# The last output of the last projection in two token parts of 96 and 192, with token tile 2 normed and stored during the second

## The chip, the core and the metric

One NeuronCore of a Trainium2 chip runs the whole program. The metric is device time in microseconds (us) of one execution; the kernel before has a median of 1068.4 us in 3 runs (1067.88 to 1070.52). TensorE is called PE here, and PEld its loads of weights; VectorE is DVE, ScalarE ACT, GpSimd POOL, and SP is the engine that issues most transfers.

## The reference

One decoder layer for 512 prompt tokens and 64 sample tokens. The change lies in its last line, and in what turns that line's result into output rows:

```python
h = layer_norm(ALPHA * x + mix @ lw['w_o'], lw['ln1_w'], lw['ln1_b'])
ff_gate, ff_up = jnp.split(h @ lw['w_ffn_in'], 2, axis=-1)
y = layer_norm(ALPHA * h + (jax.nn.silu(ff_gate) * ff_up) @ lw['w_ffn_out'], lw['ln2_w'], lw['ln2_b'])
```

D_MODEL is 1024, D_FF is 2816, so `w_ffn_out` is 2816 x 1024. The norm needs mean and variance over all 1024 channels of a token before anything of that token can be written.

## The kernel before, in words

Activations lie with channels on the 128 partitions and tokens along the free dimension: 576 tokens (T), held in two halves of 288 (TH). A product of a projection is computed with operands split in a high and a low part (x = hi + lo, both in the rounded f32 type F32R): for each 128 x 128 block of weights there are three matmuls, `w_hi`·`x_lo` (L867), `w_lo`·`x_hi` (L868) and `w_hi`·`x_hi` (L869), and every one of them loads its 128 x 128 weights itself. An output of the last projection, `("y", c, half)`, is channel tile c (of 8) for one half: 22 blocks of k, so 66 matmuls of 288 columns, into one PSUM bank.

Weights arrive in units of up to 8 blocks. For each unit ACT makes the high part (`w_hi_out`, L1526) and DVE the low part (`w_lo_out`, L782); PE waits for both before the unit's first matmul (`lo_split`). An output has units of 8, 8 and 6 blocks. Outputs come in the order of `halves_order(Y_TAIL)`; the very last is `("y", 5, 1)`, the one before it `("y", 6, 1)`. When PE has finished an output, DVE forms ALPHA·h + y: L1961 puts the two parts of h together, L1964 multiplies and adds the bank, and L1967 signals `y_ready`.

The tail of the program turns the result so that tokens lie on partitions. Tokens are cut in five tiles: 0 to 3 have 128 tokens, tile 4 has the 64 sample tokens. Tile 2 is tokens 256 to 383 and so straddles the two halves (the second half begins at 288). `turn_y` (L893) transposes one 128 x 128 block for each channel tile into two banks (`y_banks`). Then per tile t: `y_stats` (L2408 twice, L2411) gives mean and variance on DVE, ACT takes the square root (L1887), `y_norm` on DVE makes the reciprocal (L2417), the shift (L2419) and, for channels 0 to 511, two operations with the rows of ln2's weight and bias (L2428, L2431). For tiles 0, 1, 2 and 4 (`Y_SHARED`) the channels 512 to 1023 go by ACT (L1896) and POOL (L1493, L1495); tile 3's go by DVE as well. SP stores each half of a tile (L1330, L1335).

PE does the transposes of the seven ready channel tiles between blocks of the last two outputs (`Y_TURNS`): those of tiles 0 and 1 in `("y", 6, 1)`, those of tiles 2, 3 and 4 before blocks 8, 12 and 16 of `("y", 5, 1)`. Channel tile 5's own transposes follow when it is complete (`y_last`), and only then DVE can finish the statistics of tiles 2, 3 and 4 and norm them, in that order. The order on every engine is written out by hand in `schedule()` (L421 to L425), and each engine executes its part of it strictly in that order.

Of the kernel before, what the change touches and what calls it, by code (L numbers as in the profile page):

```python
# [23 lines left out]
ALU = mybir.AluOpType  # L24
# [3 lines left out]
P = 128  # L28
D = 1024
KT = D // P  # L30
SEQ, NB, NS = 512, 8, 8
T = SEQ + NB * NS
# [63 lines left out]


Y_LATE = (2, 3, 4)
Y_EARLY_C = [c for c in range(KT) if c != Y_TAIL]
Y_TURNS = {(("y", KT - 2, 1), 8): (0, range(KT)), (("y", KT - 2, 1), 12): (1, range(KT)),  # L100
           (("y", Y_TAIL, 1), 8): (2, Y_EARLY_C), (("y", Y_TAIL, 1), 12): (3, Y_EARLY_C),
# [131 lines left out]
def schedule():  # L233
# [187 lines left out]
    six, five = taken(("y", KT - 2, 1)), taken(("y", Y_TAIL, 1))  # L421
    steps += six[:2] + [("y_stats", 0, 0), ("y_stats", 0, 1)] + six[2:4] + [("y_stats", 1, 0), ("y_stats", 1, 1)]
    steps += [("y_norm", 0), six[-1]] + six[4:-1] + [("y_norm", 1)] + five[:-1]
    steps += [("y_stats", t, 0) for t in Y_LATE] + five[-1:]
    steps += [("y_last",)] + [("y_stats", t, 1) for t in Y_LATE] + [("y_norm", t) for t in Y_LATE]  # L425
    return steps, number, beside, beside_keys


# [22 lines left out]
def build_decoder_layer(nc, a, outs_):  # L451
    ctx = ExitStack()
    with ctx:
# [9 lines left out]
        def sem(name):  # L463
            return ctx.enter_context(nc.semaphore(name))
# [178 lines left out]
            sem(n) for n in ("rms_sq", "rms_sum", "rms_rstd", "branch_split"))  # L643
        mix_split, y_ready, mean_ready, centered, squared, var_ready, ln_rstd = (
            sem(n) for n in ("mix_split", "y_ready", "mean_ready", "centered", "squared", "var_ready", "ln_rstd"))
        ln_scaled, ln_hi = sem("ln_scaled"), sem("ln_hi")
        y_turned = [sem(f"y_turned{i}") for i in range(2)]
        rows_in, x_whole, y_var, y_std, y_shift = (sem(n) for n in ("rows_in", "x_whole", "y_var", "y_std", "y_shift"))
# [43 lines left out]
        def main_bank(key):  # L692
            return OUT_NO[key] % MAIN_BANKS
# [3 lines left out]
        def out_saved(eng, key):  # L697

            bank, count = bank_use[("out",) + key]
            eng.wait_ge(bank_free[bank], count)  # L700
# [7 lines left out]
        def hi_of_unit(u):  # L708
            return WH[u % NHI] if u < UNIT2 else WH2[(u - UNIT2) % NHI]
# [33 lines left out]
        def f32(ap):  # L743
            return ap.bitcast(F32)
# [81 lines left out]
        def _(pe):  # L826
# [11 lines left out]
            def main(key):  # L838
                kind, idx, half = key
                if kind == "y" and idx in Y_PAIRED:  # L840
                    if half == 0:
                        main_pair(idx)
                    return
                bank = take(main_bank(key), "out", *key)
                if kind == "mem":
                    saved(pe, "memx", 1, 0)
                    saved(pe, "memx", 1, 1)
                elif kind[:2] != "up" and kind not in ("o", "fg", "fu", "y"):
                    pe.wait_ge(x_lo_done, 5 if half else 3)
                parts = OUTS[key]  # L850
                n = MEM if kind == "mem" else TH
                for i, (u, tile, k) in enumerate(parts):
                    if (key, i) in Y_TURNS:
                        turn_y(*Y_TURNS[key, i])
                    if first_use[u] == (key, i):
                        pe.wait_ge(w_hi, u + 1)
                        lo_split(pe, u)

                    if kind == "fg" and idx == 0:
                        pe.wait_ge(ln_lo[half], k + 1)  # L860
                    elif kind[:2] == "up" and idx == 0:
                        pe.wait_ge(branch_split, 4 * int(kind[2]) + k + 1)
                    elif kind == "o" and idx == 0:
                        pe.wait_ge(mix_split, 2 * k + half + 1)
                    hi, lo = moving(key, k)
                    wh, wl = hi_of_unit(u)[:, tile, :], lo_of_unit(u)[:, tile, :]
                    pe.matmul(bank[:, 0:n], wh, lo, start=(i == 0), stop=False)  # L867
                    pe.matmul(bank[:, 0:n], wl, hi, start=False, stop=False)  # L868
                    mm = pe.matmul(bank[:, 0:n], wh, hi, start=False, stop=(i == len(parts) - 1))  # L869
                    if last_use[u] == (key, i) and u in inner_no:  # L870
                        mm.then_inc(w_used, 1)
                    if i == len(parts) - 1:
                        mm.then_inc(out_ready, 1)
                    if key in BESIDE_KEYS:
                        sample_keys(*BESIDE_KEYS[key], i)
                    if key in BESIDE:
                        if BESIDE[key][0] == "ms":
                            sample_values(BESIDE[key], KT * half + i)
                        else:
                            sample_state_out(BESIDE[key], i, len(parts))  # L880
# [3 lines left out]
            def turn_y(t, tiles):  # L884

                t0, n = TOKENS[t]
                for c in tiles:
                    j = c // 4
                    for half in range(2):
                        if t0 < TH * half + TH and t0 + n > TH * half:  # L890
                            pe.wait_ge(y_ready, Y_NO[2, half, c])
                    bank = BANK[y_banks[t][j]] if y_parts[t][j] else take(y_banks[t][j], "yT", t, j)
                    mm = pe.transpose(bank[0:n, P * (c % 4):P * (c % 4) + P], Y[2][:, c, t0:t0 + n], IDENT[:])  # L893
                    y_parts[t][j] += 1
                    if y_parts[t][j] == 4:
                        mm.then_inc(y_turned[j], 1)

            def main_pair(c):

# [301 lines left out]
            for s in SCHEDULE:  # L1201
# [49 lines left out]
                elif what == "wk":  # L1251
                    pe.wait_ge(cache_in, 32)
                    for i in range(2):
                        bank = take(T0_ + i, "cacheT", i)
                        for k in range(4):
                            mm = pe.transpose(bank[:, P * k:P * k + P], KC[:, 4 * i + k, :], IDENT[:])
                    mm.then_inc(cacheT_ready, 1)
                elif what == "Q":
                    (hgrn_pairs if rest[0] == "h" else scores)(rest)
                elif what == "B" and rest[0] != "h":  # L1260
                    turn_probs(rest)
                elif what == "turn_values":
                    turn_values(rest)
                elif what == "C" and rest[0] != "ms":
                    (hgrn_out if rest[0] == "h" else values)(rest)
                elif what == "product":
                    pair_product(*rest)
                elif what == "rms_sum":
                    h = rest[0]
                    for half in range(2):  # L1270
                        pe.wait_ge(rms_sq, 2 * h + half + 1)
                        bank = take((V_, T1_)[half], "rms", h, half)
                        pe.matmul(bank[:, 0:TH], ONES[:], RSQ[:, 2 * (h % 2) + half, :], start=True,
                                  stop=True).then_inc(rms_sum, 1)
                elif what == "mean" and rest[-1]:

                    ln, half, c, _, _ = rest
                    bank = take(MEAN_BANK[half], "mean", ln, half)
                    pe.wait_ge(tiles_summed, SUM_NO[ln, half])
                    pe.matmul(bank[:, 0:TH], ONES[:], EX[half][:], start=True, stop=False)  # L1280
                    pe.wait_ge(y_ready, Y_NO[ln, half, c])
                    pe.matmul(bank[:, 0:TH], ONES[:], Y[ln][:, c, half * TH:half * TH + TH], start=False,
                              stop=True)\
                        .then_inc(mean_ready, 1)
                elif what == "var":
                    ln, half = rest
                    bank = take(T0_, "var", ln, half)
                    for c in range(KT):
                        pe.wait_ge(squared, 16 * (ln - 1) + 8 * half + c + 1)
                        mm = pe.matmul(bank[:, 0:TH], ONES[:], SQR[:, c, :], start=(c == 0), stop=(c == KT - 1))  # L1290
                    mm.then_inc(var_ready, 1)
                elif what == "y_last":
                    for t in Y_LATE:
                        turn_y(t, [Y_TAIL])


# [604 lines left out]
        def _(dve):  # L1901
# [10 lines left out]
            def main(key):  # L1912
# [45 lines left out]
                elif kind == "y":  # L1958

                    y = Y[2][:, idx, cols]  # L1960
                    dve.tensor_tensor(y, f32(XL[:, idx, cols]), f32(XH[:, idx, cols]), ALU.add).then_inc(x_whole, 1)  # L1961
                    dve.wait_ge(out_ready, OUT_NO[key] + 1)
                    dve.wait_ge(x_whole, Y_NO[2, half, idx] - 2 * KT)
                    dve.scalar_tensor_tensor(out=y, in0=y, scalar=ALPHA, in1=bank, op0=ALU.mult, op1=ALU.add)\  # L1964
# [256 lines left out]
            for s in SCHEDULE:  # L2221
# [167 lines left out]
                elif what == "norm":  # L2389
# [11 lines left out]
                    if ln == 1:  # L2401
                        norm_lo(half, KT - 2)
                        norm_lo(half, KT - 1)
                elif what == "y_stats":
                    t, j = rest
                    n = TOKENS[t][1]
# [79 lines left out]
```

## Time and profile before

| what | us |
|---|---|
| median of 3 runs | 1068.4 |
| the profiled execution | 1068.13 |
| its span, first to last instruction | 1066.3 |
| last matmul of the last output starts, from the span's start | 1050.05 |
| from DVE's addition of it (1050.37) to the end of the span | 15.9 |

The profile is of one execution. Its span is what the rows below count in; 1.8 us of the device time lie around it. Rows give start and length in us, then engine, line, operation, `out<-in`, the tile's shape, and in brackets how long the engine had idled and for whom. A matmul's length is modelled and overlaps the next one's, so what counts is the distance between starts. "x7" is seven instructions merged into a row. A matmul of plain f32 operands appears as two instructions, a transpose or a split one (F32R) as one; the profile prints both types as f32.

### The profile page before, as it was taken

The numbers are of one execution on the slowest core, as the hardware profiler recorded it, in microseconds if no ns is written. First come the engines' busy times: TensorE is split into PE (matmuls) and PEld (weight loads), VectorE is DVE, ScalarE is ACT, GpSimd is POOL, SyncE is SP. The second block draws the span as 40 slices with busy tenths as digits, with TensorE's granted clock in tenths as the row PEclk, the third lists the DMA queues.
The fourth block names the chain that finished last, engine by engine and source line by source line (L and its number), as shares of the span: only waits on it lengthen the run. The fifth ranks groups of instructions, "written<-read, shape, count | busy, mean of one in ns | idle before, by whom it ended". The sixth has DMA issues, their size and how long they took to land.

```text
span 1066.3 us, 20893 instructions
## 1 busy us (share of the span) xinstructions
PE 1016.2 (95%) x8482; PEld 976.3 (92%) x8482; DVE 698.5 (66%) x1148; ACT 451.9 (42%) x869; POOL 161.3 (15%) x242
## 2 busy tenths in 40 slices
PE   6799999999999999999999999799999999999994
PEld 5799888988999998889999988799999999999993
DVE  5932566446778789746555676888888886632446
ACT  3633555543445554225222355545555455311221
POOL 2612000012065454510000220000000000000004
PEclk9999999999999999999999999999999999999997
DMA  9447221236322222442222434024233242323432
GB/s 278 97 130 237 60 58 43 60 98 200 99 80 62 61 61 73 118 118 80 80 80 80 144 114 119 20 82 117 81 100 98 80 118 77 114 71 94 134 99 90
DMA packets 167454, 106.73 MB, mean 100 GB/s; under 512 B 12072, under 2 KB 161248, under 8 KB 167344
## 3 DMA queue, kind: packets, MB, share of 16 engines
q1 hardware_dynamic: 161584, 85.01, 28.0%
q0 software_dynamic: 5120, 18.03, 5.3%
q10 hardware_dynamic: 656, 2.36, 0.6%
q8 instruction: 68, 1.11, 0.4%
q14 instruction: 26, 0.21, 0.1%
HBM read 99.42 MB, written 6.95 MB: 100 GB/s over the span
## 4 chain that ended last, share of the span: by engine, by line
PE 77%; DVE 12%; ACT 3%; issue 3%; DMA 3%; POOL 1%; SPq 0%; DVEq 0%; POOLq 0%; ACTq 0%
PE bank L867 13%; PE bank L868 12%; PE bank L869 12%; PE bank L960 7%; PE bank L962 7%; PE bank L963 7%; PE bank L917 3%; PE bank L915 3%; PE bank L916 3%; DMA w_raw<-in_w_mem_kv 2%; DMA sample_state<-in_state_in 1%; ACT w_hi L1526 1%; DVE decay_q L2174 1%; ACT probs L1575 1%; PE bank L983 1%
## 5 line engine op out<-in xcount | busy, mean ns | idle before, releaser
L867 PE MATMUL bank<-x_lo,w_hi 128*128 128x288 f32 x864 | 263.0, 304 | 2.3 <-DVE x_lo L2077 1.9
L868 PE MATMUL bank<-x_hi,w_lo 128*128 128x288 f32 x864 | 254.4, 294 | 0.0
L869 PE MATMUL bank<-x_hi,w_hi 128*128 128x288 f32 x864 | 254.3, 294 | 0.0
L867 PEld LDWEIGHTS bank<-x_lo,w_hi 128*128 128x128 f32 x864 | 162.7, 188 | 11.0 <-issue 8.1
L868 PEld LDWEIGHTS bank<-x_hi,w_lo 128*128 128x128 f32 x864 | 162.3, 188 | 0.1
L869 PEld LDWEIGHTS bank<-x_hi,w_hi 128*128 128x128 f32 x864 | 162.0, 188 | 0.0
L782 DVE TENSOR_TENSOR w_lo<-w_raw,w_hi 128x1024 fp32r<-128x1024 f32 x82 | 102.4, 1251 | 63.8 <-ACT w_hi L1526 63.6
L1526 ACT ACTIVATE w_hi<-w_raw 128x1024 fp32r<-128x1024 f32 x88 | 92.6, 1054 | 67.2 <-PE bank L869 42.0
L960 PE MATMUL bank<-x_sum_lo,pair_hi 128*128 128x288 f32 x320 | 95.1, 297 | 6.3 <-DVE hidden L1956 2.6
L963 PE MATMUL bank<-x_sum_hi,pair_hi 128*128 128x288 f32 x320 | 94.8, 296 | 0.0
L782 DVE TENSOR_TENSOR w_lo_out<-w_raw_out,w_hi_out 128x1024 fp32r<-128x1024 f32 (+1 forms) x30 | 35.2, 1177 | 70.1 <-ACT w_hi_out L1526 69.9
L917 PE MATMUL bank<-hidden_hi,w_hi_out 128*128 128x288 f32 x264 | 77.8, 295 | 0.0
L915 PE MATMUL bank<-hidden_lo,w_hi_out 128*128 128x288 f32 x264 | 77.8, 295 | 0.0
L916 PE MATMUL bank<-hidden_hi,w_lo_out 128*128 128x288 f32 x264 | 77.7, 294 | 0.0
L960 PE MATMUL bank<-x_lo,pair_hi 128*128 128x288 f32 x240 | 70.8, 295 | 0.7 <-DVE weight_sums_lo L2047 0.7
L963 PE MATMUL bank<-x_hi,pair_hi 128*128 128x288 f32 x240 | 70.7, 295 | 0.0
L1418 POOL TENSOR_TENSOR decay<-hb 128x128 f32<-128x128 f32 (+1 forms) x124 | 56.7, 490 | 85.1 <-DVE decay_q L2174 59.1
L1526 ACT ACTIVATE w_hi_out<-w_raw_out 128x1024 fp32r<-128x1024 f32 (+1 forms) x30 | 29.6, 987 | 92.9 <-PE bank L917 80.2
L960 PEld LDWEIGHTS bank<-x_sum_lo,pair_hi 128*128 128x128 f32 x320 | 60.4, 189 | 7.3 <-issue 5.8
L963 PEld LDWEIGHTS bank<-x_sum_hi,pair_hi 128*128 128x128 f32 x320 | 60.6, 189 | 0.0
L867 PE MATMUL bank<-branch_lo,w_hi 128*128 128x288 f32 x192 | 59.9, 312 | 0.0
L1556 ACT ACTIVATE gate<-bank 128x288 f32<-128x288 f32 x52 | 21.2, 408 | 86.8 <-PE bank L869 86.7
(336 smaller groups left out, 2501.3 us busy)
## 6 DMA issues: line engine op xcount, KB each, us to landing
w_raw<-in_w_in SPq DMA_DIRECT2D x46, 512.0 KB, 3.9
up_weights<-in_w_ffn_in SPq DMA_DIRECT2D x20, 512.0 KB, 3.9
gate_weights<-in_w_ffn_in SPq DMA_DIRECT2D x20, 512.0 KB, 5.1
w_raw_out<-in_w_ffn_out SPq DMA_DIRECT2D x20, 512.0 KB, 4.0
w_raw<-in_w_o SPq DMA_DIRECT2D x14, 512.0 KB, 3.9
w_raw<-in_w_mem_kv SPq DMA_DIRECT2D x8, 512.0 KB, 6.1
mem_ring<-in_mem_k_s POOLq DMA_DIRECT2D x8, 512.0 KB, 5.2
mem_ring<-in_mem_v_s POOLq DMA_DIRECT2D x8, 512.0 KB, 4.3
```

The costliest lines, as they stand in the source:

```text
L782: eng.tensor_tensor(lo_of_unit(u)[:, 0:n, :], raw_of(u)[:, 0:n, :], f32(hi_of_unit(u)[:, 0:n, :]), ALU.subtract).then_inc(w_lo_pool if u i ...
L867: pe.matmul(bank[:, 0:n], wh, lo, start=(i == 0), stop=False)
L868: pe.matmul(bank[:, 0:n], wl, hi, start=False, stop=False)
L869: mm = pe.matmul(bank[:, 0:n], wh, hi, start=False, stop=(i == len(parts) - 1))
L915: pe.matmul(bank[:, 0:TH], wh, lo, start=(i == 0), stop=False)
L916: pe.matmul(bank[:, 0:TH], wl, hi, start=False, stop=False)
L917: mm = pe.matmul(bank[:, 0:TH], wh, hi, start=False, stop=(i == len(parts) - 1))
L960: pe.matmul(bank[:, 0:TH], wh, xl[:, k, :], start=(first and k == 0), stop=False, skip_group_check=True)
L962: pe.matmul(bank[:, 0:TH], wl, xh[:, k, :], start=False, stop=False, skip_group_check=True)
L963: mm = pe.matmul(bank[:, 0:TH], wh, xh[:, k, :], start=False, stop=(k == KH - 1), skip_group_check=True)
L1418: pool.tensor_tensor(level_view(e[:, i, 0:w], m), v, v[:, :, m - 1:m].to_broadcast([P, w // (2 * m), 2 * m]), ALU.subtract)
L1526: return act.activation(dst, src, ACT.Copy)
```

## The change

The last output `("y", 5, 1)` is formed in two passes over the same 22 blocks. The first covers 96 columns of the half (tokens 288 to 383, so that tile 2 is complete after it), into the output's own bank; the second covers the other 192 columns (tokens 384 to 575), into the bank that `("y", 6, 1)` had. The early transposes of tile 2 stay before block 8 of the first pass; its last transpose (channel tile 5) comes before block 6 of the second pass; the early transposes of tiles 3 and 4 move before blocks 8 and 12 of the second pass. DVE adds the first 96 columns after the first pass, finishes tile 2 and norms it, and adds the 192 columns after the second. `y_last` then turns channel tile 5 for tiles 3 and 4 alone.

```diff
--- before.py
+++ after.py
@@ -96,6 +96,8 @@
 
 
 Y_LATE = (2, 3, 4)
+
+Y_CUT = 3 * P - TH
 Y_EARLY_C = [c for c in range(KT) if c != Y_TAIL]
 Y_TURNS = {(("y", KT - 2, 1), 8): (0, range(KT)), (("y", KT - 2, 1), 12): (1, range(KT)),
            (("y", Y_TAIL, 1), 8): (2, Y_EARLY_C), (("y", Y_TAIL, 1), 12): (3, Y_EARLY_C),
@@ -421,8 +423,9 @@
     six, five = taken(("y", KT - 2, 1)), taken(("y", Y_TAIL, 1))
     steps += six[:2] + [("y_stats", 0, 0), ("y_stats", 0, 1)] + six[2:4] + [("y_stats", 1, 0), ("y_stats", 1, 1)]
     steps += [("y_norm", 0), six[-1]] + six[4:-1] + [("y_norm", 1)] + five[:-1]
-    steps += [("y_stats", t, 0) for t in Y_LATE] + five[-1:]
-    steps += [("y_last",)] + [("y_stats", t, 1) for t in Y_LATE] + [("y_norm", t) for t in Y_LATE]
+    steps += [("y_stats", 2, 0)] + five[-1:] + [("y_stats", 2, 1), ("y_norm", 2)]
+    steps += [("y_stats", t, 0) for t in (3, 4)] + [("y_rest",), ("y_last",)]
+    steps += [("y_stats", t, 1) for t in (3, 4)] + [("y_norm", t) for t in (3, 4)]
     return steps, number, beside, beside_keys
 
 
@@ -643,6 +646,7 @@
             sem(n) for n in ("rms_sq", "rms_sum", "rms_rstd", "branch_split"))
         mix_split, y_ready, mean_ready, centered, squared, var_ready, ln_rstd = (
             sem(n) for n in ("mix_split", "y_ready", "mean_ready", "centered", "squared", "var_ready", "ln_rstd"))
+        first_part = sem("first_part")
         ln_scaled, ln_hi = sem("ln_scaled"), sem("ln_hi")
         y_turned = [sem(f"y_turned{i}") for i in range(2)]
         rows_in, x_whole, y_var, y_std, y_shift = (sem(n) for n in ("rows_in", "x_whole", "y_var", "y_std", "y_shift"))
@@ -848,6 +852,9 @@
                 elif kind[:2] != "up" and kind not in ("o", "fg", "fu", "y"):
                     pe.wait_ge(x_lo_done, 5 if half else 3)
                 parts = OUTS[key]
+                if key == ("y", Y_TAIL, 1):
+                    main_last(key, bank, parts)
+                    return
                 n = MEM if kind == "mem" else TH
                 for i, (u, tile, k) in enumerate(parts):
                     if (key, i) in Y_TURNS:
@@ -887,6 +894,8 @@
                 for c in tiles:
                     j = c // 4
                     for half in range(2):
+                        if t == 2 and half and c == Y_TAIL:
+                            continue
                         if t0 < TH * half + TH and t0 + n > TH * half:
                             pe.wait_ge(y_ready, Y_NO[2, half, c])
                     bank = BANK[y_banks[t][j]] if y_parts[t][j] else take(y_banks[t][j], "yT", t, j)
@@ -894,6 +903,32 @@
                     y_parts[t][j] += 1
                     if y_parts[t][j] == 4:
                         mm.then_inc(y_turned[j], 1)
+
+            def main_last(key, bank, parts):
+
+                for sub, (c0, c1) in enumerate(((0, Y_CUT), (Y_CUT, TH))):
+                    if sub:
+                        bank = take(main_bank(("y", KT - 2, 1)), "y_rest")
+                    for i, (u, tile, k) in enumerate(parts):
+                        if sub == 0 and i == 8:
+                            turn_y(2, Y_EARLY_C)
+                        elif sub and i in (8, 12):
+                            turn_y(*Y_TURNS[key, i + 4])
+                        elif sub and i == 6:
+                            out_saved(pe, key)
+                            turn_y(2, [Y_TAIL])
+                        if sub == 0 and first_use[u] == (key, i):
+                            pe.wait_ge(w_hi, u + 1)
+                            lo_split(pe, u)
+                        hi, lo = (x[:, c0:c1] for x in moving(key, k))
+                        wh, wl = hi_of_unit(u)[:, tile, :], lo_of_unit(u)[:, tile, :]
+                        last = i == len(parts) - 1
+                        pe.matmul(bank[:, c0:c1], wh, lo, start=(i == 0), stop=False, skip_group_check=True)
+                        pe.matmul(bank[:, c0:c1], wl, hi, start=False, stop=False, skip_group_check=True)
+                        mm = pe.matmul(bank[:, c0:c1], wh, hi, start=False, stop=last, skip_group_check=True)
+                        if sub and last_use[u] == (key, i) and u in inner_no:
+                            mm.then_inc(w_used, 1)
+                    mm.then_inc(out_ready if sub else first_part, 1)
 
             def main_pair(c):
 
@@ -1290,7 +1325,7 @@
                         mm = pe.matmul(bank[:, 0:TH], ONES[:], SQR[:, c, :], start=(c == 0), stop=(c == KT - 1))
                     mm.then_inc(var_ready, 1)
                 elif what == "y_last":
-                    for t in Y_LATE:
+                    for t in (3, 4):
                         turn_y(t, [Y_TAIL])
 
 
@@ -1959,6 +1994,12 @@
 
                     y = Y[2][:, idx, cols]
                     dve.tensor_tensor(y, f32(XL[:, idx, cols]), f32(XH[:, idx, cols]), ALU.add).then_inc(x_whole, 1)
+                    if key == ("y", Y_TAIL, 1):
+                        dve.wait_ge(first_part, 1)
+                        dve.wait_ge(x_whole, Y_NO[2, half, idx] - 2 * KT)
+                        dve.scalar_tensor_tensor(out=y[:, 0:Y_CUT], in0=y[:, 0:Y_CUT], scalar=ALPHA, in1=bank[:, 0:Y_CUT],
+                                                 op0=ALU.mult, op1=ALU.add).then_inc(bank_free[b], 1)
+                        return
                     dve.wait_ge(out_ready, OUT_NO[key] + 1)
                     dve.wait_ge(x_whole, Y_NO[2, half, idx] - 2 * KT)
                     dve.scalar_tensor_tensor(out=y, in0=y, scalar=ALPHA, in1=bank, op0=ALU.mult, op1=ALU.add)\
@@ -2401,6 +2442,15 @@
                     if ln == 1:
                         norm_lo(half, KT - 2)
                         norm_lo(half, KT - 1)
+                elif what == "y_rest":
+                    key = ("y", Y_TAIL, 1)
+                    bank = main_bank(("y", KT - 2, 1))
+                    y = Y[2][:, Y_TAIL, TH + Y_CUT:T]
+                    dve.wait_ge(out_ready, OUT_NO[key] + 1)
+                    dve.scalar_tensor_tensor(out=y, in0=y, scalar=ALPHA, in1=BANK[bank][:, Y_CUT:TH], op0=ALU.mult,
+                                             op1=ALU.add).then_inc(bank_free[bank], 1)
+                    saved(dve, "y_rest")
+                    dve.engine_nop().then_inc(y_ready, 1)
                 elif what == "y_stats":
                     t, j = rest
                     n = TOKENS[t][1]
```

On PE, where the first pass ends and the second begins (`hidden_lo` and `hidden_hi` are the moving operands, `w_hi_out` and `w_lo_out` the stationary ones; the last number is partitions x columns written). Of before, the last two blocks and what follows them:

```order
L867 MATMUL bank<-hidden_lo_235,w_hi_out_192 128x288
L868 MATMUL bank<-hidden_hi_257,w_lo_out_187 128x288
L869 MATMUL bank<-hidden_hi_257,w_hi_out_192 128x288
L867 MATMUL bank<-hidden_lo_236,w_hi_out_192 128x288
L868 MATMUL bank<-hidden_hi_258,w_lo_out_187 128x288
L869 MATMUL bank<-hidden_hi_258,w_hi_out_192 128x288
L893 MATMUL bank<-ident,pre_norm_155 128x128 x2
L893 MATMUL bank<-ident,pre_norm_155 64x128
L453 UNCONDITIONAL_BRANCH
```

Of the changed kernel, the same two blocks in the first pass, and the first block of the second:

```order
L926 MATMUL bank<-hidden_lo_235,w_hi_out_192 128x96
L927 MATMUL bank<-hidden_hi_257,w_lo_out_187 128x96
L928 MATMUL bank<-hidden_hi_257,w_hi_out_192 128x96
L926 MATMUL bank<-hidden_lo_236,w_hi_out_192 128x96
L927 MATMUL bank<-hidden_hi_258,w_lo_out_187 128x96
L928 MATMUL bank<-hidden_hi_258,w_hi_out_192 128x96
L926 MATMUL bank<-hidden_lo_215,w_hi_out_190 128x192
L927 MATMUL bank<-hidden_hi_237,w_lo_out_189 128x192
L928 MATMUL bank<-hidden_hi_237,w_hi_out_190 128x192
```

The 66 matmuls of 288 columns have become 66 of 96 and 66 of 192, each with its own load of the same weights. The last unit (`w_lo_out_187`) is now reached in the first pass, with no transposes of tiles 3 and 4 ahead of it. Further on in the second pass of the changed kernel, where the last transpose of tile 2 and the seven of tile 3 stand:

```order
L926 MATMUL bank<-hidden_lo_220,w_hi_out_190 128x192
L927 MATMUL bank<-hidden_hi_242,w_lo_out_189 128x192
L928 MATMUL bank<-hidden_hi_242,w_hi_out_190 128x192
L902 MATMUL bank<-ident,pre_norm_155 128x128
L926 MATMUL bank<-hidden_lo_221,w_hi_out_190 128x192
L927 MATMUL bank<-hidden_hi_243,w_lo_out_189 128x192
L928 MATMUL bank<-hidden_hi_243,w_hi_out_190 128x192
L926 MATMUL bank<-hidden_lo_222,w_hi_out_190 128x192
L927 MATMUL bank<-hidden_hi_244,w_lo_out_189 128x192
L928 MATMUL bank<-hidden_hi_244,w_hi_out_190 128x192
L902 MATMUL bank<-ident,pre_norm_155 128x128 x7
L926 MATMUL bank<-hidden_lo_223,w_hi_out_191 128x192
```

One transpose of tile 2 has come into the stream, and tile 3's seven stand 30 matmuls of the first pass and 24 of the second behind where they stood. On DVE, of before, from the split of the last weight unit to the norm of tile 2 (`bn` and `bn_mean_var` are the statistics, `out_tokens` the rows to store):

```order
L782 TENSOR_TENSOR w_lo_out_187<-w_raw_out_183,w_hi_out_192 128x768
L2408 BN_STATS bn<-bank 128x6 x2
L2408 BN_STATS bn<-bank 64x6
L1961 TENSOR_TENSOR pre_norm_155<-x_lo,x_hi 128x288
L1964 SCALAR_TENSOR_TENSOR pre_norm_155<-pre_norm_155,bank 128x288
L1967 ISA
L2408 BN_STATS bn<-bank 128x6
L2411 BN_AGGR bn_mean_var<-bn 128x2
L2408 BN_STATS bn<-bank 128x6
L2411 BN_AGGR bn_mean_var<-bn 128x2
L2408 BN_STATS bn<-bank 64x6
L2411 BN_AGGR bn_mean_var<-bn 64x2
```

Of the changed kernel, from the same split on:

```order
L786 TENSOR_TENSOR w_lo_out_187<-w_raw_out_183,w_hi_out_192 128x768
L2458 BN_STATS bn<-bank 128x6
L1996 TENSOR_TENSOR pre_norm_155<-x_lo,x_hi 128x288
L2000 SCALAR_TENSOR_TENSOR pre_norm_155<-pre_norm_155,bank 128x96
L2458 BN_STATS bn<-bank 128x6
L2461 BN_AGGR bn_mean_var<-bn 128x2
L2467 RECIPROCAL bn_rstd<-bn_rstd 128x1
L2469 SCALAR_TENSOR_TENSOR softmax_stats<-bn_mean_var,bn_rstd 128x1
L2478 SCALAR_TENSOR_TENSOR out_tokens_161<-bank,bn_mean_var,ln_w_rows 128x512
L2481 SCALAR_TENSOR_TENSOR out_tokens_161<-out_tokens_161,bn_rstd,ln_b_rows 128x512
L2458 BN_STATS bn<-bank 128x6
L2458 BN_STATS bn<-bank 64x6
```

The addition (now 96 columns), the second half of tile 2's statistics and its whole norm have moved ahead of the first statistics of tiles 3 and 4; the addition of 192 columns follows behind them.

## Rows read from the trace of the kernel before

**Rows 1.** The page: span, busy time by engine, shares of the chain that ended last.

```profile
span 1066.3 us, 20893 instructions
...
PE 1016.2 (95%) x8482; PEld 976.3 (92%) x8482; DVE 698.5 (66%) x1148; ACT 451.9 (42%) x869; POOL 161.3 (15%) x242
...
PE 77%; DVE 12%; ACT 3%; issue 3%; DMA 3%; POOL 1%; SPq 0%; DVEq 0%; POOLq 0%; ACTq 0%
```

**Rows 2.** Stretches: length; busy PE, PEld, DVE, ACT, POOL; clock; DMA.

```profile
1042.98:1050.40 7.42, 7.36 (x56) 7.11 (x56) 5.57 (x9) 1.51 (x2) 3.58 (x2) 1.00 0.23 89
1050.40:1066.30 15.90, 0.52 (x3) 0.28 (x3) 9.32 (x20) 2.36 (x5) 6.20 (x4) 0.65 0.25 82
```

**Rows 3.** Timeline of PE, last output: start, length, what, idle before.

```profile
1038.65 0.30 PE L867 MATMUL bank<-hidden_lo,w_hi_out 128*128 128x288 f32 x1
...
1041.84 0.93 PE L893 MATMUL bank<-ident,pre_norm 128*128 128x128 f32 x7
1042.98 0.37 PE L867 MATMUL bank<-hidden_lo,w_hi_out 128*128 128x288 f32 x1 [0.21 <-DVE w_lo_out L782]
...
1044.65 0.93 PE L893 MATMUL bank<-ident,pre_norm 128*128 128x128 f32 x7
1045.33 0.38 PE L867 MATMUL bank<-hidden_lo,w_hi_out 128*128 128x288 f32 x1
1045.55 0.29 PE L868 MATMUL bank<-hidden_hi,w_lo_out 128*128 128x288 f32 x1
...
1050.05 0.29 PE L869 MATMUL bank<-hidden_hi,w_hi_out 128*128 128x288 f32 x1
```

**Rows 4.** Timeline of DVE during the last output.

```profile
1041.21 1.62 DVE L782 TENSOR_TENSOR w_lo_out<-w_raw_out,w_hi_out 128x1024 fp32r<-128x1024 f32 x1
...
1044.68 1.82 DVE L782 TENSOR_TENSOR w_lo_out<-w_raw_out,w_hi_out 128x768 fp32r<-128x768 f32 x1
...
1050.37 0.46 DVE L1964 SCALAR_TENSOR_TENSOR pre_norm<-pre_norm,bank 128x288 f32<-128x288 f32 x1 [1.68 <-PE bank L869]
```

**Rows 5.** Timeline, matmuls of 8 columns between two of 288, with loads.

```profile
443.80 0.54 PEld L1198 LDWEIGHTS bank<-q_exp_b,sample_state 128*128 128x128 f32 x4
443.93 0.51 PE L1198 MATMUL bank<-q_exp_b,sample_state 128*128 128x8 f32 x4
...
444.26 0.19 PEld L867 LDWEIGHTS bank<-branch_lo,w_hi 128*128 128x128 f32 x1
444.29 0.38 PE L867 MATMUL bank<-branch_lo,w_hi 128*128 128x288 f32 x1
```

**Rows 6.** Timeline, split products of 256 columns.

```profile
18.96 0.28 PE L867 MATMUL bank<-mem_lo,w_hi 128*128 128x256 f32 x1
...
19.30 0.28 PE L867 MATMUL bank<-mem_lo,w_hi 128*128 128x256 f32 x1
```

**Rows 7.** Timeline, eight plain f32 products of 128 columns.

```profile
203.83 1.95 PE L1099 MATMUL bank<-probs_T,mem_v 128*128 128x128 f32 x16
205.54 0.38 PE L867 MATMUL bank<-x_lo,w_hi 128*128 128x288 f32 x1
```

**Rows 8.** Timeline of DVE, POOL and SP from the last addition on.

```profile
1051.37 0.70 DVE L2408 BATCH_NORM_STATS2 bn<-bank 128x6 f32<-128x512 f32 x1 [0.54 <-PE bank L893]
...
1052.22 0.64 DVE L2408 BATCH_NORM_STATS2 bn<-bank 128x6 f32<-128x512 f32 x1
...
1053.82 0.10 DVE L2417 RECIPROCAL bn_rstd<-bn_rstd 128x1 f32<-128x1 f32 x1
...
1055.48 0.15 DVE L2417 RECIPROCAL bn_rstd<-bn_rstd 128x1 f32<-128x1 f32 x1
...
1058.84 0.15 DVE L2417 RECIPROCAL bn_rstd<-bn_rstd 64x1 f32<-64x1 f32 x1
...
1060.05 1.67 POOL L1493 TENSOR_TENSOR out_tokens<-out_tokens,ln_w_rows 64x512 f32<-64x512 f32 x1 [1.69 <-ACT out_tokens L1896]
...
1063.09 0.50 SPq L1335 DMA_DIRECT2D out_y_s<-out_tokens  x1
```

**Rows 9.** Stretches, as in rows 2: PE half idle, and the next.

```profile
308.00:311.40 3.40, 1.44 (x38) 1.14 (x41) 3.21 (x5) 1.85 (x5) 1.03 (x4) 0.95 0.40 97
311.40:314.80 3.40, 3.40 (x53) 3.34 (x44) 3.08 (x4) 1.94 (x3) 3.40 (x5) 0.55 0.02 5
```

## The prediction

> **What bounds the kernel now.** First the page: PE is busy for 95% of the span and carries 77% of the chain that ended last [rows 1]. That is an average, and the change lies in the last 28 us, so two stretches come next [rows 2]. From 1042.98 to 1050.40 PE is busy for 7.36 of 7.42 us: PE sets the time, and each matmul that is added there shows in full. From 1050.40 to the end PE works for 0.52 of 15.90 us: there a chain through DVE, then ACT and POOL, then the last store sets it. The change takes work out of the second stretch and puts matmuls into the first.
>
> The timelines give the joint. The last output starts at 1038.65 [rows 3]. After 24 matmuls and tile 2's seven transposes PE waits for the low part of the second weight unit: DVE makes it from 1041.21 for 1.62 us [rows 4], and PE goes on at 1042.98, 0.15 after DVE ends [rows 3]. The last matmul starts at 1050.05, a next one would at 1050.18, and DVE adds the bank from 1050.37, 0.19 after that point [rows 3, 4]. DVE's split of the third unit ends at 1044.68 + 1.82 = 1046.50 [rows 4]; PE now comes to that unit more than a microsecond later, since both sets of seven transposes stand ahead of it.
>
> **What a narrower matmul costs.** This decides. At 288 columns starts lie 0.133 us apart (24 from 1038.65 to 1041.84) [rows 3], at 256 columns 0.113 (three from 18.96 to 19.30) [rows 6]. No split matmul of the trace is narrower, so 96 and 192 columns are to be bounded. From below: if only columns counted, 288's 0.133 would give 0.044 and 0.089. From above: 0.133 each. The nearest row in form is one with the same 128x128 load and almost nothing to stream: four matmuls of 8 columns. Their loads and the next one begin 443.80 and 444.26, 0.46 for four, 0.115 each [rows 5]. Seven transposes of 128 columns give (0.93 - 0.27)/6 = 0.11, with 0.27 as one's length (their 0.93 runs to the end of the last) [rows 3], and sixteen plain f32 instructions of 128 columns 1.71/16 = 0.107 [rows 7]. So 8 and 128 columns cost the same: the load of 128 columns of 4-byte weights is a floor of 0.107 to 0.115, which 256 columns just hide. I take 0.112 for both widths. A block then costs 0.224 instead of 0.133.
>
> The Trainium skill bears on this in TensorE: Matmul & The Clock Gate, section Back-to-back issue gap: a sustained stream of load and matmul pairs runs at some 81 ns for 128 columns. By that the two widths would take 0.08 to 0.09 and the result would be that of the first rival below. The rows say 0.107 to 0.115 for loads of 4-byte weights [rows 3, 5, 7], and the measurement decides; it leaves the page's figure a small chance.
>
> **The first pass.** 24 matmuls of 0.112 bring PE to tile 2's transposes at 1041.34 instead of 1041.84. The seven take 0.77: 0.68 to the next start, and the first split matmul behind them is 0.22 from its successor instead of 0.133 [rows 3]. PE is then back at 1042.1 and stands until 1042.98, since DVE's order up to there is the same. The first 0.5 us won is wait. The next 24 end at 1042.98 + 0.08 + 24 x 0.112 = 1045.75, and now PE meets the third unit before DVE has split it: wait to 1046.50 + 0.15 = 1046.65. The cover that transposes gave to this split is gone. The last 18 end at 1046.65 + 2.02 = 1048.67.
>
> **The second pass.** It needs no new weights. 66 x 0.112 = 7.39; one transpose and its change of kind 0.19; tiles 3 and 4, 2 x 0.77 = 1.54. It ends at 1048.67 + 9.12 = 1057.79. Before, the same point (where a next matmul would start) is 1050.18. **PE: +7.6 us.** The transpose of tile 2 before block 6 needs DVE's addition of 96 columns. PE gets there 2.02 after the first pass ends, and the addition takes at most 0.46 after a signal of some 0.15 [rows 4], so this new wait costs nothing; it would cost if DVE were still in an earlier norm, but its queue holds one statistic and L1961's sum ahead of the addition, from 1046.50 on, 2 us before it is needed. The second bank was freed by DVE before 1041.21 [rows 4].
>
> **The tail.** Of DVE's chain after the last addition, tile 2's second statistics go (from 1051.37 to 1052.22, 0.85) and its norm goes (from 1053.82 to 1055.48, 1.66) [rows 8]. Both are hidden now: from 1048.67 to 1057.79 DVE has that 2.5 us, the first statistics of tile 2, 3 and 4 and two additions, under 6 us in all. The last addition has 192 columns instead of 288: 0 to 0.3 less, I take 0.1, as an operation has a fixed part. Tile 3's norm, today 1055.48 to 1058.84 [rows 8], may run a little quicker without POOL's work for tile 2 beside it, 0 to 0.3; I take 0. ACT, POOL and the last store of tile 4 follow as now: POOL from 1060.05, the store issued at 1063.09 [rows 8]. Nothing else is late next, since this chain is one string. **Tail: -2.6 us**, between -2.4 and -3.1.
>
> **Sum.** +7.6 - 2.6 = +5.0 on the profiled execution's 1068.13: **1073.1 us**, 0.47% longer. The median of the runs shown is 0.27 above that execution, which is within their spread. With 0.107 in place of 0.112 the sum is 18 x 0.005 + 66 x 0.005 = 0.4 less, with 0.133 for the 192 columns 1.4 more; with the tail's bounds the case spans 1071.7 to 1075.2.
>
> **Rivals.**
>
> *Columns alone count: no change that can be told.* The price is 0.044 and 0.089. For it speaks that 256 and 288 columns lie nearly in proportion (0.113 to 0.133); against it, that 8 columns are no faster than 128 [rows 3, 5, 7]. PE waits for both weight units as above, so the first pass ends at 1046.65 + 18 x 0.044 = 1047.44; the second takes 66 x 0.089 + 1.73 = 7.6 and ends at 1055.05, +4.9. Less 2.6 that is +2.3: 1070.4. The mechanism that keeps even this from a gain is DVE's split of the third unit: whatever a matmul costs, the first pass can't end before 1046.65. It becomes faster than before only if the second pass were under 5.3 us. Chance 0.11.
>
> *Short split products fall to the rate of plain f32.* A plain product of 128 columns is two instructions of 0.107, or 0.214, which is four array cycles for a column at 2.4 GHz [rows 7]; 288 split columns in 0.133 are little over one [rows 3]. If the rounded type kept its single rate only for the wide shapes that this trace has (256 and 288), 96 columns would cost 0.16 and 192 columns 0.32. First pass: 24 x 0.16 to 1042.5, transposes to 1043.3, 42 x 0.16 with the change of kind to 1050.1; second pass 66 x 0.32 + 1.73 = 22.9, to 1073.0, +22.8; less 2.6 is +20.2: 1088.3. For it: nothing in the trace shows a narrow split matmul, so nothing excludes it. Against it: the type and the instruction are the same at either width. Chance 0.13. The Trainium skill, in FP8 and Floating Point Precision, section TensorE Precision Notes, gives four passes to true FP32 and has the reduced form truncate what it reads, with no word of a width; by that this case doesn't happen. No run here shows it.
>
> *The tail isn't shortened, or the clock falls.* Should ACT, POOL or a store of tile 4 be held by something that I don't see, the result is +7.6, 1075.7. The clock was granted at half for a stretch of 3.4 us after PE had been busy for only 1.44 of 3.40 us [rows 9]; at 1.2 GHz loads would take 0.22, and 3.4 us of that cost 1.7 more, 1074.8. In both passes PE has no wait over a microsecond, so this is unlikely. Together 0.06.
>
> The forecast has what is left, 0.70.
>
> **How the numbers follow.** A measurement of this kernel tells from no change what is over 0.3%, 3.2 us: 1065.2 to 1071.6. Slower: nearly all of the forecast (0.65 of 0.70), the second rival 0.13, the third 0.06, and 0.01 of the first: 0.85. Same: 0.05 and most of the first rival, 0.09: 0.14. Faster: 0.01. The range is to hold 8 in 10: it takes in the forecast, the third rival and most of the first, from 1069.8 to 1076.6, and leaves out the second (0.13) and edges.
>
> **What would show it.** The new matmuls (L926 to L928): starts 0.112 apart at both widths, against 0.044 and 0.089, or 0.16 and 0.32. Right before the third unit's first matmul a wait of 0.9 us for DVE's L786, and before the second unit's one near 0.9. The last matmul's start near 1057.7. DVE's norm of tile 2 between 1050.8 and 1054.5, its store before the last output is done. From DVE's addition of 192 columns to the end of the span 13.3 us, where it was 15.9. I am wrong if the two widths have different distances, or if that last stretch is not shorter by 2.4 us at least.

## The result and the profile after

The changed kernel takes 1076.5 us (median of 4, 1075.29 to 1077.66) against 1068.1 (1067.27 to 1070.52) for the one before (also 4 runs, one more than before the prediction): ratio 1.0069, 95% interval 1.0052 to 1.0086. It is slower by some 8 us, where 5.0 were forecast. The profiled execution took 1076.99.

The timeline of PE in the changed kernel's last output, to be held against rows 3 (start, length, what, idle before):

```profile
1039.74 0.21 PE L926 MATMUL bank<-hidden_lo,w_hi_out 128*128 128x96 f32 x1
...
1040.00 0.28 PE L926 MATMUL bank<-hidden_lo,w_hi_out 128*128 128x96 f32 x1
1040.12 0.28 PE L927 MATMUL bank<-hidden_hi,w_lo_out 128*128 128x96 f32 x1
...
1042.35 0.97 PE L902 MATMUL bank<-ident,pre_norm 128*128 128x128 f32 x7
1044.04 0.28 PE L926 MATMUL bank<-hidden_lo,w_hi_out 128*128 128x96 f32 x1 [0.73 <-DVE w_lo_out L786]
...
1046.62 0.28 PE L928 MATMUL bank<-hidden_hi,w_hi_out 128*128 128x96 f32 x1
1047.71 0.29 PE L926 MATMUL bank<-hidden_lo,w_hi_out 128*128 128x96 f32 x1 [0.81 <-DVE w_lo_out L786]
...
1048.61 0.28 PE L928 MATMUL bank<-hidden_hi,w_hi_out 128*128 128x96 f32 x1
...
1049.51 0.41 PE L927 MATMUL bank<-hidden_hi,w_lo_out 128*128 128x96 f32 x1
1049.73 0.41 PE L928 MATMUL bank<-hidden_hi,w_hi_out 128*128 128x96 f32 x1
...
1052.15 0.41 PE L927 MATMUL bank<-hidden_hi,w_lo_out 128*128 128x192 f32 x1
1052.36 0.41 PE L928 MATMUL bank<-hidden_hi,w_hi_out 128*128 128x192 f32 x1
...
1060.97 0.27 PE L926 MATMUL bank<-hidden_lo,w_hi_out 128*128 128x192 f32 x1
1061.08 0.28 PE L927 MATMUL bank<-hidden_hi,w_lo_out 128*128 128x192 f32 x1
...
1061.86 0.28 PE L928 MATMUL bank<-hidden_hi,w_hi_out 128*128 128x192 f32 x1
```

Three things are to be read. Starts are 0.11 us apart with 96 columns (1040.00, 1040.12) and with 192 (1060.97, 1061.08). PE stands idle twice, until 1044.04 and until 1047.71, for DVE's splits. And from 1048.7 on distances rise to 0.213, for 96 and for 192 columns. The same output by stretch (length; busy PE, PEld, DVE, ACT, POOL; clock; DMA) shows why:

```profile
1039.74:1048.80 9.06, 7.52 (x67) 7.21 (x66) 8.71 (x11) 2.31 (x3) 6.55 (x4) 1.00 0.30 107
1048.80:1055.60 6.80, 6.80 (x34) 6.80 (x34) 1.11 (x3) 0.00 (x0) 0.00 (x0) 0.50 0.11 40
1055.60:1062.10 6.50, 6.50 (x59) 6.36 (x58) 3.19 (x8) 1.07 (x2) 2.98 (x2) 1.00 0.21 82
```

For 6.8 us the granted clock is 0.50, that is 1.2 GHz; before the change it was 1.00 from 1042.98 to the output's end [rows 2]. DVE from the first addition on, where rows 4 and 8 stood before:

```profile
1050.82 0.26 DVE L2000 SCALAR_TENSOR_TENSOR pre_norm<-pre_norm,bank 128x96 f32<-128x96 f32 x1 [1.81 <-PE bank L928]
1054.95 0.70 DVE L2458 BATCH_NORM_STATS2 bn<-bank 128x6 f32<-128x512 f32 x1 [3.88 <-PE bank L902]
...
1057.31 0.75 DVE L2481 SCALAR_TENSOR_TENSOR out_tokens<-out_tokens,bn_rstd,ln_b_rows 128x512 f32<-128x512 f32 x1
...
1062.17 0.35 DVE L2450 SCALAR_TENSOR_TENSOR pre_norm<-pre_norm,bank 128x192 f32<-128x192 f32 x1 [2.92 <-PE bank L928]
1063.00 0.70 DVE L2458 BATCH_NORM_STATS2 bn<-bank 128x6 f32<-128x512 f32 x1 [0.48 <-PE bank L902]
...
1064.66 0.10 DVE L2467 RECIPROCAL bn_rstd<-bn_rstd 128x1 f32<-128x1 f32 x1
...
1067.70 0.15 DVE L2467 RECIPROCAL bn_rstd<-bn_rstd 64x1 f32<-64x1 f32 x1
```

DVE has normed its half of tile 2 by 1058.06, 4 us before the last addition, and POOL is through with the other half at 1060.56. From that addition (1062.17) to the end of the span (1075.19) it is 13.0 us; before it was 15.95, from 1050.37 [rows 4].

| part, profiled executions | before | after | difference |
|---|---|---|---|
| start of the last output | 1038.65 | 1039.74 | +1.1 |
| its first to its last matmul's start | 11.39 | 22.12 | +10.7 |
| last addition to the span's end | 15.95 | 13.01 | -2.9 |
| device time | 1068.13 | 1076.99 | +8.9 |

The parts add up to the whole. The first one isn't the change's: between profiles of kernels with the same instructions ahead of it, that start lay between 1038.6 and 1046.0.

### The profile page after: what moved, and what is told of

It is laid out like the page before. It is cut to its first block, busy times and chain, and to the rows that moved or that the text cites. A ratio compares the mean times of both kernels' runs of the same rounds, so it can differ in the third digit from the quotient of the medians.

```text
span 1075.2 us, 21026 instructions
## 1 busy us (share of the span) xinstructions
PE 1025.8 (95%) x8548; PEld 985.9 (92%) x8548; DVE 698.7 (65%) x1149; ACT 452.2 (42%) x869; POOL 161.7 (15%) x242
## 4 chain that ended last, share of the span: by engine, by line
PE 77%; DVE 13%; ACT 3%; issue 3%; DMA 2%; POOL 1%; SPq 0%; DVEq 0%; POOLq 0%; ACTq 0%
PE bank L874 12%; PE bank L875 12%; PE bank L876 12%; PE bank L995 7%; PE bank L998 7%; PE bank L997 7%; PE bank L952 3%; PE bank L950 3%; PE bank L951 3%; DMA sample_state<-in_state_in 1%; DMA w_raw<-in_w_mem_kv 1%; ACT w_hi L1561 1%; DVE decay_q L2215 1%; ACT probs L1610 1%; PE bank L1018 1%
```

## The experiments

The theory after the result: at full clock the two passes take 7.5 us more than the one, as forecast, and the fall of the clock adds 3.2. Of the 7.5 us some 6.0 are loads of the same weights a second time (an estimate: 132 matmuls at 0.112 less 66 at 0.133), and most of the rest are the two waits. The rivals on the clock were that narrow streaming (few columns for each load) alone makes it fall, or the two waits alone. Each kernel is the changed one with one edit, until said otherwise. Ratios are to the kernel before, timed again beside these runs; its medians there were 1068.8, 1069.3 and 1069.5 us.

**Narrow streaming taken away, waits kept** (`wide_first`; the added columns are never used):

```diff
+                        if sub == 0:
+                            hi, lo = (x[:, 0:2 * Y_CUT] for x in moving(key, k))
+                            c1 = 2 * Y_CUT
```

> The changed kernel, but every matmul of the first pass streams 192 columns of the half instead of 96; the 96 further columns are written to the bank and never used, the output stays the same. Matmul distances stay at the floor of 0.112 us at full clock and both waits for DVE's splits stay. If the fall of the clock to 1.2 GHz (6.8 us in the changed kernel) comes from streaming only 96 columns per weight load, it is gone, and the median is 3.4 us below the changed kernel's 1076.5, about 1073.1. If it comes from the two waits of 1 us, the fall stays and the median is 1076.5.

Measured: 1074.0 us, ratio 1.0038 (1.0021 to 1.0054), 2.5 us below the changed kernel's median where 3.4 were expected. Its profile, the same stretch as above and the rest of the output:

```profile
1039.74:1048.80 9.06, 7.55 (x67) 7.20 (x65) 8.71 (x11) 2.31 (x3) 6.58 (x4) 1.00 0.29 105
1048.80:1058.90 10.10, 10.10 (x92) 9.96 (x90) 4.34 (x10) 1.08 (x2) 2.97 (x2) 1.00 0.17 66
```

PE is as idle as in the changed kernel (7.55 against 7.52 us busy), the clock stays at 1.00, and the output takes 18.91 us from first to last matmul instead of 22.12. So the fall costs 3.21 us, and the waits alone don't bring the clock down. What 66 needless doublings of a matmul's columns cost is measured below, 0.06 us.

**A wait taken away, narrow streaming kept** (`turns_in_first`):

```diff
-                        if sub == 0 and i == 8:
-                            turn_y(2, Y_EARLY_C)
-                        elif sub and i in (8, 12):
-                            turn_y(*Y_TURNS[key, i + 4])
+                        if sub == 0 and i in (8, 12, 16):
+                            turn_y(*Y_TURNS[key, i])
```

> The changed kernel with the transposes of tiles 3 and 4 back before blocks 12 and 16 of the output's first pass (96 columns), where they stood before. They cover DVE's split of the third unit, so that wait (0.9 us of PE idle) goes. If narrow streaming makes the clock fall: it still falls, and the time is 1.0 us below the changed kernel, 1075.5. If the waits make it fall: one of the two is left, the fall should shrink or vanish, 1072.2.

Measured: 1073.2 us, ratio 1.0036 (1.0020 to 1.0051); first to last matmul 17.84. Its first 9 us:

```profile
1038.64:1047.70 9.06, 8.34 (x77) 8.13 (x76) 8.71 (x11) 2.31 (x3) 6.54 (x4) 1.00 0.29 106
```

PE is busy 0.8 us more and the clock stays. So 96 columns with one of the two waits don't bring it down either. Against `wide_first` it is 18.91 - 17.84 = 1.07 us less, of which 0.06 is the streaming of fewer columns (see `wide_and_turns`).

**The cut at 192**, so that the narrow pass comes second, where there are no waits, and **at 144** (`cut192`, `cut144`; one line each):

```diff
-Y_CUT = 3 * P - TH
+Y_CUT = 192
```

> The changed kernel with the cut at 192: the first pass has 192 columns, the second 96. The same number of loads at a floor of 0.112. If narrow streaming makes the clock fall: no fall during the first pass, and one some microseconds into the second, which touches less work before the output ends; 1073.5 to 1076. If the waits make it fall: it falls at the same place as in the changed kernel, near 1048.9 of the span, 1076.5.

> The changed kernel with the cut at 144: two passes of 144 columns, both waits of 1 us still there. By what the runs so far show, the clock falls only where narrow streaming and the waits come together: with 96 columns in the first pass it fell in every profile, with 192 in none. At 144 either may happen; whichever it is bounds how many columns of idle-broken streaming keep the clock. Without a fall: 18.9 us from the output's first to its last matmul; with it 22.1.

Measured: 1074.0 us (1.0053, 1.0034 to 1.0071) and 1073.6 us (1.0039, 1.0024 to 1.0053). Neither profile has a fall; first to last matmul 18.80 and 18.82. A stretch of each follows, of the second pass of `cut192` and of the first of `cut144`:

```profile
1052.00:1062.00 10.00, 9.99 (x92) 9.86 (x90) 4.40 (x10) 1.07 (x2) 2.97 (x2) 1.00 0.17 65
```

```profile
1039.74:1048.80 9.06, 7.54 (x66) 7.22 (x66) 8.71 (x11) 2.40 (x3) 6.55 (x4) 1.00 0.31 111
```

The fall that narrow streaming alone was to bring in the second pass of `cut192` did not come. In these profiles it takes both, 96 columns and the two waits; with 144 columns and both waits it isn't there. (The expectation of `cut144` says that the clock fell in every profile with 96 columns in the first pass; it had not fallen in `turns_in_first`.)

Each of these kernels has one profile, so a rival is that the moment decides, and not the kernel. Two things on record speak against it. The last output of `wide_first` starts at 1039.74 of its span, as the changed kernel's does, with waits of the same length. And all eight timed runs of `cut144` take 1072.8 to 1074.8 us at a mean granted clock of 0.988 or 0.989, while the changed kernel's eight take 1075.2 to 1077.9 at 0.983 to 0.986. For 192 columns the timed runs don't settle it: three of the ten of `cut192` took 1078.7 to 1078.9, at 0.983 to 0.988, and no profile shows why. How the columns and the waits each count by themselves stays open.

**The changed kernel once more** (`changed_again`, no edit):

> The changed kernel once more, for a second profile beside the kernels that differ from it by one edit. If the fall of the clock in the last output belongs to the kernel and not to one execution, it is there again at the same place (some 9 us after the last output starts) and costs 3.2 us; the time is 1076.5. If it depends on how the executions fall in time, the profile may show none, and single times lie near 1073 as well as 1076.

Measured: 1077.3 us (1075.21 to 1077.91), ratio 1.0064 (1.0044 to 1.0084). The fall is there at the same place:

```profile
1039.88:1048.55 8.67, 7.13 (x63) 6.83 (x62) 8.31 (x11) 2.31 (x3) 6.27 (x4) 1.00 0.31 111
1048.55:1055.40 6.85, 6.85 (x35) 6.85 (x35) 0.84 (x2) 0.00 (x0) 0.28 (x1) 0.51 0.10 39
```

First to last matmul is 22.12 again, and none of the kernel's eight timed runs is under 1075.2. So the fall belongs to the kernel and not to one execution.

**Both edits together** (`wide_and_turns`):

> Both edits of before together: the first pass streams 192 columns (96 unused), and the transposes of tiles 3 and 4 stand in the first pass. No fall of the clock. If the load is the only floor, the last output takes as long as with the transposes alone, 17.8 us from first to last matmul, and the time is the same, some 1072 to 1073; a cost of streaming more columns would show as a longer output.

Measured: 1072.5 us, ratio 1.0031 (1.0018 to 1.0044); first to last matmul 17.90. Against `turns_in_first` only the columns differ: streaming 192 for 96 costs 0.06 us over 66 matmuls. Against `wide_first` only the place of the transposes differs: the wait's removal gives back 18.91 - 17.90 = 1.01 us.

**The floor by itself** (`half_load`): each matmul of the last output loads only 64 of the 128 weight columns and writes 64 partitions, so the kernel leaves out half of that channel tile. The three matmul lines that follow the edit write `bank[0:64, c0:c1]` in place of `bank[:, c0:c1]`.

```diff
-                        wh, wl = hi_of_unit(u)[:, tile, :], lo_of_unit(u)[:, tile, :]
+                        wh, wl = hi_of_unit(u)[:, tile, 0:64], lo_of_unit(u)[:, tile, 0:64]
```

> The changed kernel, but in the last output every matmul has only the first 64 weight columns as its stationary operand, so half of the last channel tile is left out; the columns streamed stay 96 and 192. If the floor of 0.112 us is the load of 128 weight columns, matmuls of the first pass come down to about 0.06 and those of the second to 0.08 to 0.09 (192 columns streamed); if it is a floor of each instruction, both stay at 0.112.

Its timeline, in the first pass and, at full clock again, in the second:

```profile
1041.08 0.22 PE L928 MATMUL bank<-hidden_hi,w_hi_out 128*64 128x96 f32 x1
1041.14 0.22 PE L926 MATMUL bank<-hidden_lo,w_hi_out 128*64 128x96 f32 x1
1041.20 0.22 PE L927 MATMUL bank<-hidden_hi,w_lo_out 128*64 128x96 f32 x1
...
1057.53 0.25 PE L926 MATMUL bank<-hidden_lo,w_hi_out 128*64 128x192 f32 x1
1057.62 0.25 PE L927 MATMUL bank<-hidden_hi,w_lo_out 128*64 128x192 f32 x1
1057.71 0.25 PE L928 MATMUL bank<-hidden_hi,w_hi_out 128*64 128x192 f32 x1
```

Distances are 0.06 with 96 columns and 0.09 with 192. The floor is the load of weight columns and halves with them; once it is under the streaming time, columns count, at the 0.089 that proportion to 288 gives. The clock fell here too, for 6.8 us:

```profile
1040.63:1047.34 6.71, 4.13 (x57) 3.63 (x55) 6.35 (x9) 2.31 (x3) 4.38 (x3) 1.00 0.29 103
1047.34:1054.17 6.83, 5.60 (x41) 5.63 (x42) 3.10 (x5) 0.00 (x0) 2.14 (x2) 0.50 0.20 78
```

But PE, with faster matmuls, waits longer for the same splits, 1.16 and 2.08 us, and is busy for 4.13 of 6.71 us ahead of the fall. So this fall says nothing of the two shorter waits. The single run took 1074.7 us.

**The early norm alone** (`late_tile2`: two passes, but tile 2 finished behind the last addition):

```diff
-    steps += [("y_stats", 2, 0)] + five[-1:] + [("y_stats", 2, 1), ("y_norm", 2)]
+    steps += [("y_stats", 2, 0)] + five[-1:]
...
-    steps += [("y_stats", t, 1) for t in (3, 4)] + [("y_norm", t) for t in (3, 4)]
+    steps += [("y_stats", t, 1) for t in Y_LATE] + [("y_norm", t) for t in Y_LATE]
```

> The two passes of the changed kernel, but tile 2's second statistics and norm on DVE, ACT and POOL stand behind the last addition, as before the change. It measures what the early norm alone is worth: I expect the tail to be 2.5 us longer than in the changed kernel, about 1079.0, with TensorE's part and the fall of the clock unchanged. A rival: the early norm was worth nothing, since the tail is bound by something else, 1076.5.

Measured: 1080.9 us, ratio 1.0099 (1.0075 to 1.0123); last addition to end 15.36 us against 13.01, so the early norm is worth 2.35 us. The clock fell as in the changed kernel, and first to last matmul is 22.12. The medians differ by 2 us more; in the profiled execution the last output starts at 1042.4, 2.7 us later than in the changed kernel, which isn't this edit's.

**Another way to shorten the tail** (edits of the kernel before; `dve_tile4`, run twice, and `pool_tile3`):

```diff
-Y_SHARED = (0, 1, 2, 4)
+Y_SHARED = (0, 1, 2)
```

> The kernel before the change, where channels 512 to 1023 of tile 4 (the 64 sample tokens) are normed by DVE instead of ACT and POOL. It tests the reading that the tail is one string that ends in ACT 0.78, POOL 1.67 and 1.25. Two more DVE operations of 0.75 replace them: the last store is issued about 1.0 us sooner, 1067.4 against 1068.4. If the last store is bound by something else, no change.

> The kernel before with tile 4's second half on DVE, once more, to narrow its interval, which held no change by a hair. The profile's tail was 1.6 us shorter; if that is the whole effect, the ratio is 0.9985 and the interval leaves 1 out.

> The kernel before with tile 4 wholly on DVE and, in exchange, channels 512 to 1023 of tile 3 on ACT and POOL. DVE's string gets 1.5 us shorter than in dve_tile4 and POOL's longer: POOL ends tile 2 at 1058.4 and needs 3.3 more. The later of the two is then POOL at 1061.7, about as in dve_tile4 (tail 14.3 us); if POOL runs slower beside DVE, it is worse.

Measured: `dve_tile4` 1067.6 us, ratio 0.9990 (0.9976 to 1.0004), and in the second set 1067.0 us, 0.9977 (0.9966 to 0.9987); `pool_tile3`, with `(0, 1, 2, 3)`, 1069.6 us, 0.9995 (0.9979 to 1.0010). The end of tile 4 in the second `dve_tile4` profile, where POOL stood in rows 8:

```profile
1061.35 0.73 DVE L2428 SCALAR_TENSOR_TENSOR out_tokens<-bank,bn_mean_var,ln_w_rows 64x512 f32<-64x512 f32 x1
...
1062.12 0.74 DVE L2431 SCALAR_TENSOR_TENSOR out_tokens<-out_tokens,bn_rstd,ln_b_rows 64x512 f32<-64x512 f32 x1
1062.89 0.50 SPq L1335 DMA_DIRECT2D out_y_s<-out_tokens  x1
```

From the last addition to the end it is 14.3 us in both profiles, 1.6 less than before, with PE's part untouched. The last store is issued 1.1 us sooner after the addition, about the 1.0 expected; the other 0.5 lie between that issue and the end, and no run shows why. This is the one version that beats both kernels, by some 0.2%, and only the second run's interval shows it against the kernel before. `pool_tile3` has 14.8, with this on DVE beside POOL's longer work:

```profile
1062.97 1.03 DVE L2419 SCALAR_TENSOR_TENSOR softmax_stats<-bn_mean_var,bn_rstd 128x1 f32<-128x1 f32 x1
...
1064.70 1.18 DVE L2431 SCALAR_TENSOR_TENSOR out_tokens<-out_tokens,bn_rstd,ln_b_rows 128x512 f32<-128x512 f32 x1
...
1068.25 0.97 DVE L2431 SCALAR_TENSOR_TENSOR out_tokens<-out_tokens,bn_rstd,ln_b_rows 64x512 f32<-64x512 f32 x1
```

Elsewhere the first takes 0.16 us (tile 2's, in the same profile), and the other two, where POOL is idle, 0.75 us (at 1067.03 in the changed kernel's profile) and 0.74 (1062.12 above). DVE was expected to end 1.5 us sooner than in `dve_tile4`; from the addition to its end it takes 11.55 us against 11.60, and POOL ends before it, at 1068.67. What the shorter list of work should have gained is lost again on DVE; that POOL's work beside it is the cause is likely and not shown. Against the kernel before no change can be told.

## Why the prediction was right, and where it was not

- *The cost of a narrow matmul* was right: 0.112 at both widths. The two rivals about it fell, columns alone (0.044 and 0.089) and plain f32's rate (0.16 and 0.32). `half_load` shows the cause, a load of 128 columns. The Trainium skill's page TensorE: Matmul & The Clock Gate, section Back-to-back issue gap, has some 81 ns for such pairs at 128 columns; the trace does not bear that out for 4-byte weights, where 96, 144 and 192 columns all take 0.11 us.
- *The waits for DVE's splits* were right in place; the starts on either side of them lie 1.00 and 1.09 us apart, which is 0.89 and 0.98 over a matmul's 0.11, where 0.9 each was said. (The 0.73 and 0.81 in the rows count from the modelled end of the matmul before.) Removing the second gave 1.01 us back.
- *PE's sum* was right without the clock: `wide_first`, whose clock stays, needs 7.52 us more than before from first to last matmul, against 7.6 worked out.
- *The tail* was mis-sized by a little: 2.9 us shorter, not 2.6. The norm of tile 2 gave the 1.66 forecast, its statistics 0.79 where 0.85 was said. The part taken at 0, tile 3's norm without POOL's work for tile 2 beside it, went from 3.35 to 3.04 us; in `late_tile2`, where that work stands beside it again, it is 3.35. The stretch from the addition to the first statistics went from 1.00 to 0.83.
- *The sign on tile 2's norm* came late: DVE does it from 1056.25 to 1058.06, not between 1050.8 and 1054.5. The second statistics wait until 1054.95 for PE's last transpose of tile 2, which the slow stretch delays. It is still hidden behind the second pass.
- *The clock* is the step that failed. The prediction said "In both passes PE has no wait over a microsecond, so this is unlikely", and priced 3.4 us at 1.2 GHz at 1.7. It fell for 6.8 us and cost 3.2. That is why 1076.5 lies outside the forecast's own 1071.7 to 1075.2. The argument looked only at the length of one wait; two waits of 0.7 to 0.8 us among matmuls of 96 columns were enough.
- *The range* held by luck. No case of the prediction gave a time between 1075.7 and 1088.3; the median lies 0.07 us under the upper bound of 1076.6, and the second set of runs, at 1077.3, lies over it. The forecast's own 1071.7 to 1075.2 is also wider than its terms: they give 1072.2 to 1074.7.

## What to carry to other kernels

A matmul whose columns stream faster than its weights load costs as much as the load. Cutting an output in two therefore repeats every load, here 66 x 0.112 = 7.4 us less the 1.4 that the columns save, for a tail that gets 2.9 us shorter. Shorten the string of the tail itself first, as moving one half tile between engines did. And where narrow matmuls meet waits, look at the granted clock: here streaming useless columns, or moving other PE work into a wait, kept it.

## What the runs showed of the hardware

The clock fell for 6.8 us behind a stretch in which PE was busy for 7.52 of 9.06 us and no wait was over 0.81 us. So it was in three profiles of three with 96 columns and both waits (the changed kernel twice, `late_tile2`). With the same waits and 144 or 192 columns it stayed in three of three (`cut144`, `wide_first`, `cut192`), and with 96 columns and one wait in one of one (`turns_in_first`). `half_load` fell with waits of 1.16 and 2.08 us. With the clock at 1.2 GHz a load-bound matmul takes 0.213 us, whether it streams 96 or 192 columns. At 2.4 GHz a load of 128 columns of 4-byte weights sets 0.11 us for 96, 144 and 192 columns streamed, and one of 64 columns sets 0.06 us for 96.
